# A mixer kernel's first block: one tile's threshold counted by ScalarE, settling steps spaced out, and sums of squares made inside the projection

## The edit

The tile of 1024 score columns is taken out of VectorE's two groups of tallies; ScalarE counts it as it does the sample rows, in steps 14 to 44, and VectorE only chooses its next candidate. The other five tiles' tallies get two half passes in every third step up to 60, so that they end at step 65 instead of 72. Settling takes one tile in three steps instead of one a step. The SiLU of a piece is issued three pieces after its taps instead of one. The squares of q and k are made by GpSimd in blocks of 256 columns, after the widest tile is settled, since they use its words; TensorE sums them after pieces 69 to 92, and VectorE copies the sums out before it settles the sample rows.

```diff
--- before.py
+++ after.py
@@ -328,6 +328,17 @@
         self.n_chosen_by_counts += 1
         self.ready[tiles[0]] = self.n_chosen_by_counts
 
+    def begin_signs(self, dve, i, sem):
+
+        rows, _ = self.scores[i]
+        col = slice(i, i + 1)
+        self.tally(dve, i, 0.0, ALU.is_ge, self.count)
+        dve.wait_ge(self.counted, self.n_counted)
+        dve.tensor_scalar(self.short[0:rows, col], self.count[0:rows, col], float(TOPK), -1.0, ALU.is_lt, ALU.mult).then_inc(self.shorted, 1)
+        self.n_chosen += 1
+        dve.wait_ge(self.shorted, self.n_chosen)
+        dve.tensor_scalar(self.cand[0:rows, col], self.short[0:rows, col], 1 << 30, None, ALU.bitwise_xor).then_inc(sem, 1)
+
     def choose_by_signs(self, dve, i, n, tallied, sem):
 
         rows, sc = self.scores[i]
...
@@ -376,8 +388,8 @@
     def settle(self, dve, i, prefix, sem, n):
 
         rows, sc = self.scores[i]
-        _, tie = self.place(i)
         sc, w = sc[0:rows, :], sc.shape[1]
+        tie = self.junk[0:rows, 0:w]
         thr, need = self.value[0:rows, i:i + 1], self.need[0:rows, i:i + 1]
         dve.wait_ge(self.counted, self.n_counted)
         dve.wait_ge(sem, n)
@@ -454,6 +466,10 @@
     qi_dup = k.view(m.take(NI * 2 * DI), NI, 2 * DI)
     w_half = k.view(m.take(NT * NI), NT, NI)
     NTAP = 6
+    SILU_LAG = 3
+    SQUARE_TILE = FIRST_C + 3
+    sum_at = lambda i: 3 * (SQUARE_TILE + 1) + i * 3 // 4
+    assert sum_at(4 * 2 * G - 1) < 3 * NF
     c_pieces = [(0, 384), (384, 384), (768, 256)]
     tap = [k.view(tap_at + j * 384, 384) for j in range(NTAP)]
     tap_of = lambda i: tap[i % NTAP]
@@ -491,18 +507,24 @@
     assert tap_at + NTAP * 384 <= LASTING - NS
     order = (7, 4, 2, 6, 5, 3)
     m.take(GATE_WORDS)
+    top_at = m.at
     top = Threshold(k, [(P, k.scP[t]) for t in order] + [(NS, scS)], m.at)
     assert top.end + LS // 4 <= k.split
     PROMPT, SAMPLE = list(range(NT - FIRST_SEL)), [NT - FIRST_SEL]
-    HALVES = (PROMPT[0:3], PROMPT[3:6])
+    WIDEST = PROMPT[0]
+    COUNTED = PROMPT[1:]
+    HALVES = (COUNTED[0:3], COUNTED[3:5])
+    HALF_MASKED = (4, 6)
+    wide_out = k.view(top.end, SEQ // 4).bitcast(mybir.dt.int8)
+    k.square_at = [sc_at[NT - 1] + NT * P // 2, sc_at[NT - 1] + NT * P // 2 + 256] + [top_at + LS // 4 + i * 256 for i in range(2)]
     signs_out = k.view(top.end, LS // 4).bitcast(mybir.dt.int8)[0:NS, :]
 
...
@@ -545,11 +567,15 @@
 
     SIGNS_AT = OWN_AT + 5
     in_samples = lambda s: S_AT <= s < OWN_AT
-    tallies_in = lambda s: (1, 2, 2, 1, 1)[(s - S_AT) % S_STEP] if in_samples(s) else 1
-    step_at = [P_AT + 6, P_AT + 9] + [s for s in range(PREP_AT, LAST) for _ in range(tallies_in(s))]
+    tallies_in = lambda s: (1, 2, 2, 1, 1)[(s - S_AT) % S_STEP] if in_samples(s) else 2 if OWN_AT < s < 3 * FIRST_C + 4 and s % 3 == 0 else 1
+    WIDE_AT = P_AT + 4
+    wide_signs = lambda s: s - WIDE_AT if WIDE_AT < s < WIDE_AT + Threshold.PASSES else 0
+    step_at = [P_AT + 7, P_AT + 9] + [s for s in range(PREP_AT, LAST) for _ in range(tallies_in(s))]
     steps = [(half, n) for n in range(Threshold.PASSES) for half in range(2)]
     step_at = step_at[0:len(steps)]
     SETTLE_AT = step_at[-1] + 1
+    SETTLE_EVERY = 3
+    assert SETTLE_AT + 1 + SETTLE_EVERY * (NT - FIRST_SEL - 1) < LAST
     signs_at = list(range(SIGNS_AT, 3 * FIRST_C)) + [s for s in range(3 * FIRST_C, LAST) if s % 3 != 2]
     signs_at = signs_at[0:Threshold.PASSES - 1]
     assert len(signs_at) == Threshold.PASSES - 1 and signs_at[-1] < LAST - 4
@@ -651,6 +677,14 @@
             for n in range(NF + 1):
                 if n and n + 1 < NF:
                     low(n + 1)
+                f = n - SQUARE_TILE
+                if f == 0:
+                    k.lengths.prepare(pool)
+                    pool.wait_ge(*Steps.widest_settled)
+                if 0 <= f < 2 * G:
+                    pool.wait_ge(silued, 3 * (f + 1))
+                    for i in range(4 * f, 4 * f + 4):
+                        k.lengths.square(pool, i)
                 if n == 0:
                     pool.wait_ge(kept, kept_at[0, 2])
                     for lo in (0, DI):
@@ -810,6 +844,11 @@
                     own_products()
                 if s == OWN_AT + 2:
                     own_sums()
+                for i in range(4 * 2 * G):
+                    if sum_at(i) == s:
+                        if i == 0:
+                            pe.wait_ge(s_drained, 4)
+                        k.lengths.sum(pe, i)
             turn(NF - 1, 2)
 
         @staticmethod
@@ -893,8 +932,15 @@
 
             def tally_signs(n):
                 act.wait_ge(signs_chosen, n)
+                if n == 1:
+                    act.wait_ge(wide_sum, Threshold.PASSES - 1)
                 act.activation(signs_out, scS[0:NS, :], ACT.Sign, scale=-1.0, bias=top.value[0:NS, SAMPLE[0]:SAMPLE[0] + 1],
                                accum_out=top.count[0:NS, SAMPLE[0]:SAMPLE[0] + 1]).then_inc(signs_sum, 1)
+
+            def tally_wide(n):
+                act.wait_ge(wide_chosen, n)
+                act.activation(wide_out, k.scP[order[WIDEST]], ACT.Sign, scale=-1.0, bias=top.value[:, WIDEST:WIDEST + 1],
+                               accum_out=top.count[:, WIDEST:WIDEST + 1]).then_inc(wide_sum, 1)
 
             def taps(f, c):
                 i = 3 * f + c
@@ -956,19 +1002,22 @@
                 if 0 <= y < 4 and u < 2:
                     keep_page(y, 2 * u)
                     keep_page(y, 2 * u + 1)
+                if wide_signs(s):
+                    tally_wide(wide_signs(s))
                 if signs(s):
                     tally_signs(signs(s))
                 if n > FIRST_C:
                     f = n - 1 - FIRST_C
                     taps(f, j)
-                    if 3 * f + j:
-                        silu((3 * f + j - 1) // 3, (3 * f + j - 1) % 3)
+                    if 3 * f + j >= SILU_LAG:
+                        silu(*divmod(3 * f + j - SILU_LAG, 3))
             keep_turned(NF - 1, 2)
             for i in range(3 * (CF - 1), 3 * CF):
                 taps(CF - 1, i % 3)
-                silu((i - 1) // 3, (i - 1) % 3)
+                silu(*divmod(i - SILU_LAG, 3))
                 beside(i - 3 * (CF - 1))
-            silu(CF - 1, 2)
+            for i in range(3 * CF - SILU_LAG, 3 * CF):
+                silu(*divmod(i, 3))
 
         @staticmethod
         def vector(dve, beside):
@@ -1106,27 +1155,33 @@
                     taps_left(s - 3 * FIRST_C - 4)
                 if s == SIGNS_AT - 1:
                     dve.wait_ge(masked, len(PROMPT) + 1)
-                    top.tally_lane(dve, SAMPLE, 0)
-                    dve.wait_ge(top.counted, top.n_counted)
-                    dve.tensor_scalar(top.short[0:NS, 6:7], top.count[0:NS, 6:7], float(TOPK), -1.0, ALU.is_lt, ALU.mult).then_inc(top.shorted, 1)
-                    top.n_chosen += 1
-                    dve.wait_ge(top.shorted, top.n_chosen)
-                    dve.tensor_scalar(top.cand[0:NS, 6:7], top.short[0:NS, 6:7], 1 << 30, None, ALU.bitwise_xor).then_inc(signs_chosen, 1)
+                    top.begin_signs(dve, SAMPLE[0], signs_chosen)
+                for half, p in [steps[i] for i, at in enumerate(step_at) if at == s]:
+                    if p == 0:
+                        dve.wait_ge(masked, HALF_MASKED[half])
+                    top.tally_lane(dve, HALVES[half], p, half)
+                    if half == 1:
+                        top.choose_lane(dve, COUNTED, p)
+                if s == WIDE_AT:
+                    dve.wait_ge(masked, 1)
+                    top.begin_signs(dve, WIDEST, wide_chosen)
+                if wide_signs(s - 1):
+                    top.choose_by_signs(dve, WIDEST, wide_signs(s - 1), wide_sum, wide_chosen)
                 if signs(s - 1):
                     top.choose_by_signs(dve, SAMPLE[0], signs(s - 1), signs_sum, signs_chosen)
-                for half, p in [steps[i] for i, at in enumerate(step_at) if at == s]:
-                    if p == 0:
-                        dve.wait_ge(masked, 3 * (half + 1))
-                    top.tally_lane(dve, HALVES[half], p, half)
-                    if half == 1:
-                        top.choose_lane(dve, PROMPT, p)
                 if s == SETTLE_AT:
-                    settled = top.count_above(dve, PROMPT, sem, 0)
-                if SETTLE_AT < s <= SETTLE_AT + len(PROMPT):
-                    settled = top.settle(dve, s - SETTLE_AT - 1, prefix, sem, settled)
+                    dve.wait_ge(wide_chosen, Threshold.PASSES)
+                    settled = top.count_above(dve, PROMPT, sem, top.repair(dve, WIDEST, sem, 0))
+                tile, rest_of = divmod(s - SETTLE_AT - 1, SETTLE_EVERY)
+                if rest_of == 0 and 0 <= tile < len(PROMPT):
+                    settled = top.settle(dve, tile, prefix, sem, settled)
+                    if tile == WIDEST:
+                        Steps.widest_settled = sem, settled
```

(38 more changed lines are left out.)

## The computation

```python
def l2norm(x):
    return x * lax.rsqrt(jnp.sum(x * x, axis=-1, keepdims=True) + EPS)
...
    score = jnp.where(causal[None], score, -jnp.inf)
    _, sel = lax.top_k(score, n_sel)
...
    h = rmsnorm(x, norm_mix)
    proj = h @ w_in
...
    conv = jax.nn.silu(conv)
    qg, kg, vg = jnp.split(conv.astype(f32), [GDN_K, 2 * GDN_K], axis=-1)
    qg = l2norm(qg.reshape(B, T, N_HEADS_GDN, HEAD_DIM_K)) * (HEAD_DIM_K ** -0.5)
    kg = l2norm(kg.reshape(B, T, N_HEADS_GDN, HEAD_DIM_K))
```

## The kernel as it stood

| what | value |
|---|---|
| time, median of 3 runs | 2033.75 us (2027.48 to 2034.29) |
| the profiled execution: its own time, its span | 2035.29 us, 2033.5 us |
| TensorE busy (matmul) | 1836.2 us, 90% of the span |
| VectorE busy | 1176.3 us, 58% |
| ScalarE busy | 682.3 us, 34% |
| GpSimd busy | 282.3 us, 14% |
| mean granted TensorE clock | 0.951 |

### One profiled run, no edit

One profiled execution on the slowest core, in us unless ns is written; L12 is line 12 of the kernel. 1 busy time (PEld: TensorE's weight loads), 2 busy tenths in 40 slices (PEclk: granted clock), 3 DMA queues, 4 the chain that ended last, 5 costly groups with the idle time before them and its releaser, 6 DMA issues. The chain is left out here.

```text
span 2033.5 us, 34772 instructions
## 1 busy us (share of the span) xinstructions
PE 1836.2 (90%) x13377; PEld 1589.5 (78%) x13377; DVE 1176.3 (58%) x2280; ACT 682.3 (34%) x1376; POOL 282.3 (14%) x317
## 2 busy tenths in 40 slices
PE   5999999979698977997777798999999999999997
PEld 4888899968388864666554687999999999999996
DVE  4269777996756646764333466554445455555546
ACT  5342247646523333553322344211212122111113
POOL 5324323212510002001233000000000000000000
PEclk8999999999699986998999899999999999999999
DMA  6224322111200006105899641111111111111102
GB/s 155 74 69 122 96 83 73 32 32 49 67 2 3 2 23 229 66 2 166 304 370 329 219 143 61 53 42 42 43 52 42 42 47 66 44 42 42 42 32 88
DMA packets 121984, 177.42 MB, mean 87 GB/s; under 512 B 33256, under 2 KB 73833, under 8 KB 121692
## 3 DMA queue, kind: packets, MB, share of 16 engines
q1 hardware_dynamic: 104476, 118.05, 18.0%
q0 software_dynamic: 17344, 57.16, 8.8%
HBM read 156.64 MB, written 18.01 MB: 86 GB/s over the span
## 5 line engine op out<-in xcount | busy, mean ns | idle before, releaser
L2603 PE MATMUL banks<-front_h_hi,front_w_hi 128*128 128x364 f32 (+2 forms) x744 | 255.8, 344 | 23.8 <-ACT work L847 6.7
L2603 PE MATMUL banks<-h_hi,ml_up_hi 128*128 128x364 f32 (+1 forms) x768 | 253.8, 330 | 1.8 <-DVE h_lo L2794 1.8
L2604 PE MATMUL banks<-h_lo,ml_up_hi 128*128 128x364 f32 (+1 forms) x768 | 253.6, 330 | 0.0
L2605 PE MATMUL banks<-h_hi,ml_up_lo 128*128 128x364 f32 (+1 forms) x768 | 253.6, 330 | 0.0
L3031 DVE TENSOR_TENSOR x<-x,banks 128x512 f32<-128x512 f32 x256 | 176.0, 687 | 126.0 <-PE banks L2605 125.8
L2604 PE MATMUL banks<-front_h_lo,front_w_hi 128*128 128x364 f32 (+2 forms) x744 | 248.0, 333 | 0.0
L2605 PE MATMUL banks<-front_h_hi,front_w_lo 128*128 128x364 f32 (+2 forms) x744 | 247.9, 333 | 0.0
L2603 PE MATMUL banks<-ml_down_hi,ml_hid_hi 128*128 128x512 f32 x512 | 200.1, 391 | 2.5 <-DVE ml_hid_lo L3009 2.5
L2604 PE MATMUL banks<-ml_down_lo,ml_hid_hi 128*128 128x512 f32 x512 | 199.9, 390 | 0.0
L2605 PE MATMUL banks<-ml_down_hi,ml_hid_lo 128*128 128x512 f32 x512 | 199.7, 390 | 0.0
L299 DVE TENSOR_SCALAR_CACHE_REDUCE work<-arena,work 128x1024 bf16<-128x1024 f32 (+3 forms) x194 | 174.9, 955 | 0.5
(11 more groups left out here) (457 smaller groups left out, 3310.8 us busy)
## 6 DMA issues: line engine op xcount, KB each, us to landing
upper<-in_cache_k SPq DMA_DIRECT2D x128, 256.0 KB, 4.7
upper<-in_cache_v POOLq DMA_DIRECT2D x112, 256.0 KB, 5.4
arena<-in_w_up SPq DMA_DIRECT2D x32, 512.0 KB, 4.2
arena<-in_w_down SPq DMA_DIRECT2D x32, 512.0 KB, 5.6
work<-in_w_in POOLq DMA_DIRECT2D x30, 512.0 KB, 4.5
op_raw<-in_w_out SPq DMA_DIRECT2D x24, 512.0 KB, 3.6
arena<-in_x_prompt SPq DMA_DIRECT2D x8, 512.0 KB, 4.8
upper<-in_cache_v SPq DMA_DIRECT2D x16, 256.0 KB, 5.4
```

What stands on the lines that cost most here:

```text
L2603: pe.matmul(out, lh, rh, start=start, stop=False)
L2604: pe.matmul(out, lh, rl, start=False, stop=False)
L2605: return pe.matmul(out, ll, rh, start=False, stop=stop)
```

## Expected

TensorE was taken to set the projection's pace until VectorE falls behind, with VectorE's settling of the samples setting the end afterwards. The terms -25 + 13.7 + 9 + 3 - 1 came to no change: 2032 us, within 2023 to 2042.

## On the chip

The edit cost 0.73% of the run time.

The kernel became slower: 2048.01 us (median of 6 runs, 2045.48 to 2053.27) against 2034.02 us before on the same chip (6 runs), ratio 1.0073, 95% interval 1.0057 to 1.0088. The profiled execution spans 2044.1 us, before 2033.5 us. Nearly all of it happens inside the first block: the last piece of the projection ends at 513.35 us instead of 502.09 (+11.3), and VectorE's first instruction of the next block starts at 562.03 us instead of 549.91 (+12.1). From there to the end the two executions take 1482.1 us (after) and 1483.6 us (before).

A forecast was written before the change was run, and what follows sets the result against it.

The forecast's parts named there:

- the price of a sum: Between the projection's products: a sum of 512 columns costs about 0.86 us, the 32 of 256 columns about 13.7 us.
- The wait for the widest tile: After piece 69 the first sums wait for squares until this tile is settled: TensorE waits some 9 us, clock about 3.
- That removes most of those 25 us: Projection, 400 to 460 us: fewer, earlier VectorE tallies remove most of TensorE's idle 19 us and clock loss of 6.
- After the projection: VectorE's sample settling still sets the end; lengths copy leaves it (0.7 us), GpSimd's gating may cost as much; -1 us.
- The way to slower that the prediction named: The settling comes later still and the squares hold GpSimd's weight remainders too, 2046 us; slower by over 0.5% had 0.14.

The follow-up runs named there:

- the lengths back: The whole change, but squares, sums and copy of the lengths return behind the projection: 2024.16 us against 2035.15 before, ratio 0.9947.

## Afterwards

### Why the prediction was wrong

No change was forecast, 2032 us within 2023 to 2042; measured were 2048.01 us, a loss of 0.7%. The order of events was as foreseen: the squares of q and k wait until the widest tile of scores is settled, TensorE waits for the first square, and the sums of squares then stand between the pieces of the projection. What these steps cost was not as foreseen.

- **The main cause: the sums of squares were moved into the projection, where TensorE sets the pace.** Before, 16 sums of 512 columns ran behind the projection while VectorE settled the sample rows. They ended at 533.0 us, the settling at 536.2 us, so the next steps did not wait for them. Now 32 sums of 256 columns stand between the pieces, and one costs 0.67 us there (a tile of three pieces takes 14.77 us with four sums and 12.08 us without), 21.5 us for 32. With 32 instead of 256 columns in each sum, and TensorE's wait for the first square unchanged, the kernel took 2036.39 us (one run) instead of 2048.01. With 28 of the sums left out and four put behind the last piece, which also spares TensorE that wait, it took 2029.54 us.
- **The step that failed: the price of a sum.** It was taken as half of the 0.86 us at which sums of 512 columns followed each other behind the projection, 13.7 us for 32. For the columns alone half was right: between sums of 256 and of 32 columns a column cost 1.7 ns, so 256 of them cost 0.43 us. What the prediction put at nothing is the break in the stream of products, some 0.24 us for each sum (an estimate: 0.67 - 0.43), 7.7 us for 32. Sums of 512 columns that followed each other at 0.86 us, 1.7 ns for a column, do not show it. In the trace the weights of the sum, and of the product behind it, are not loaded ahead (weight loads idle for 0.23 and 0.41 us around one sum); that this is the whole of the break is argued and not tried. This term was 7.8 us too small. With 21.5 us in its place the prediction's own sum gives about 2041 us.
- **The wait for the widest tile: seen, undersized, and less of a cost than it looks.** Predicted were 9 us of waiting and 3 us of clock. The wait was 13.7 us, and the granted clock was 0.50 (1.2 GHz) from 390 to 402 us, after TensorE had stood idle since 384.4 us. The tile that holds it took 29.87 us: 15.8 us over three pieces and three sums, of which some 2 us are left for the clock. Why VectorE came to this settling later than counted was not broken down. But with the first sums four pieces later the wait shrank to 2.3 us and the time only to 2046.34 us, a change within the noise; TensorE waited for ScalarE's banks instead, 7.2 us in two waits, and later tiles took up to 18.91 us. VectorE is late there whoever waits for it.
- **"That removes most of those 25 us": too much for that part alone.** With squares, sums and copy put back behind the projection, the widest tile by ScalarE, the spaced settling and the later SiLU brought the kernel to 2024.16 us (ratio 0.9947 to before). In the last eleven tiles that is 12.3 us less, of 26.7 us lost there. The counting and settling of the widest tile still come as one block of VectorE work, and ScalarE still waits for the choices for the sample rows behind it (one tile takes 20.19 us there). In the changed kernel the old idle time did vanish, but mostly, as far as the runs show, because TensorE itself had become slower and VectorE could keep up: without the sums, the squares kept, 17.7 us over the undisturbed 132.9 us were lost in these tiles again.
- **The last two errors nearly cancel, and that is luck.** The prediction booked VectorE's lateness as gone (-25 us) and put part of it back as the wait (+12 us), -13 us together. The trace gives -26.7 + 15.7 = -11 us, and the runs give -12.3 us for the rest of the change and 1.7 us for the wait. By the runs the two terms were each wrong by more than 10 us, with opposite signs. So the price of the sums is the largest error that remains.
- **After the projection: near in size, wrong in its reason.** Expected was -1 us, as the copy of the lengths leaves VectorE's path, with GpSimd's gating of z as a possible loss. From the last piece to the next block it took 48.7 us instead of 47.8. The copy did not leave that path: it takes 0.67 us ahead of the settling of the sample rows, and VectorE has no gap from 514.7 us until that settling ends at 552.3 us. The settling ended 38.9 us after the last piece instead of 34.1, in part since GpSimd's gating runs beside it; what follows it took 9.8 us instead of 13.8.
- The ledger of the projection, from the ends of the tiles: -26.7 (old losses) + 20.8 (the 31 sums that stand before the last piece's end) + 15.7 (the wait, its clock and the rest) + 1.4 (the stretch started that much later) = +11.2 us; measured +11.3. The prediction had -25 + 13.7 + 12. The later start was not foreseen; in the four kernels that share the code up to there it was 1.4 to 2.7 us. The way to slower that the prediction named, at 2046 us, was that the settling comes later still and holds GpSimd's weight remainders too. The settling did come later, but in the whole block TensorE waited only 0.4 us for a remainder: the time came close by another way.

The 18.5 us between the kernel with and without the sums are less than 32 x 0.67 us and the wait, since without them TensorE is faster and waits for VectorE more often: over the undisturbed tiles 36.5 us are lost with the sums and 17.7 us without.

### What to carry to other kernels

Small matmuls cost nothing only where the engine is waiting anyway; before moving some into a dense stream, price them by what the stream loses per insertion (the time of the stream with and without), not by their rate among their own kind. Each insertion here had a price of its own, some 0.24 us beside its columns, so fewer and wider ones should cost less; that was not tried. When one engine is late, a wait that is taken away can return at the next thing which depends on that engine, as it did here, so count its lateness once, and ask which work of the late engine itself went away. A change of several parts should be timed in parts: here one part was worth -0.5% and the other more than undid it.

### What the runs showed of the hardware

- A float32 sum of 256 columns with 40 weights per row, alone between products that follow at 0.165 us, costs 0.67 us; of 32 columns, 0.29 us. That is 1.7 ns for a column and, as an estimate from the two, 0.24 us for the insertion itself.
- VectorE's operations with two buffers as inputs slow down beside GpSimd: 54 taps of 384 columns took 742 ns each, and 838 ns with GpSimd's squares in the same stretch.
- Behind the projection the later of two such instructions pays. Alone, the last step but one of settling the sample rows took 2.41 us on VectorE (first fence, the lengths back). In the whole change it started 0.37 us after one of GpSimd's gating products and took 3.10 us, while that product took its 1.25 us (second fence). Before, VectorE started first: its step took 2.41 us, and GpSimd's product, which started 0.58 us later, took 2.96 us (third fence), where the median of its eight was 1.27 us. All eight took 14.94 us after, beside the settling (fourth fence), 12.02 us before, and 10.36 us with the lengths back, when the settling was over.

```profile
522.47 2.41 DVE L413 SCALAR_TENSOR_TENSOR work<-arena,work 64x2112 bf16<-64x2112 f32 x1
```

```profile
548.08 1.25 POOL L1270 TENSOR_TENSOR work<-work,arena 64x512 f32<-64x512 f32 x1
...
548.45 3.10 DVE L413 SCALAR_TENSOR_TENSOR work<-arena,work 64x2112 bf16<-64x2112 f32 x1
```

```profile
532.05 2.41 DVE L401 SCALAR_TENSOR_TENSOR work<-arena,work 64x2112 bf16<-64x2112 f32 x1
...
532.63 2.96 POOL L1213 TENSOR_TENSOR upper<-upper,arena 128x512 f32<-128x512 f32 x1 [8.05 <-ACT upper L1285]
```

```profile
533.18 14.94 POOL L1268 TENSOR_TENSOR upper<-upper,arena 128x512 f32<-128x512 f32 x8
```

The Trainium skill states in "SBUF — State Buffer", section "Who interferes with whom", that a VectorE instruction with two inputs in this memory contends with a GpSimd instruction that reads it, and that the later of the two waits. The trace agrees, with one pair in each order above; the profile gives the length of an instruction and not how much of it was waiting.
